# The choice of the first run's second tile moved beside projections, and the context's last projections moved behind V rows

**Trace summary.** One profiled execution on the slowest core, in us unless ns is written; L12 is line 12 of the kernel. 1 busy time (PEld: TensorE's weight loads), 2 busy tenths in 40 slices (PEclk: granted clock), 3 DMA queues, 4 the chain that ended last, 5 costly groups with the idle time before them and its releaser, 6 DMA issues.

```text
span 3760.8 us, 31121 instructions
## 1 busy us (share of the span) xinstructions
PE 2767.8 (74%) x10826; PEld 1548.4 (41%) x10826; DVE 2216.8 (59%) x4294; ACT 588.9 (16%) x1409; POOL 1697.6 (45%) x1556
## 2 busy tenths in 40 slices
PE   5899986348798788797247772989899920677389
PEld 3557485224553334647123220434466620332133
DVE  2321269987576898736979448233611399944732
ACT  1210010011421220001001110221400100111021
POOL 0000025456474568603575777750000057577776
PEclk8999998569898899999578996999999965899799
DMA  6654479999898889957798999984144589999999
GB/s 214 235 202 152 145 269 390 399 310 362 299 336 318 307 274 398 390 194 281 226 399 316 378 409 407 377 324 145 46 140 140 175 262 347 330 364 405 410 384 367
DMA packets 402342, 1111.92 MB, mean 296 GB/s; under 512 B 37139, under 2 KB 91603, under 8 KB 401420
## 3 DMA queue, kind: packets, MB, share of 16 engines
q0 software_dynamic: 223024, 811.71, 57.5%
q1 hardware_dynamic: 179164, 298.22, 22.6%
HBM read 1105.52 MB, written 4.29 MB: 295 GB/s over the span
## 4 chain that ended last, share of the span: by engine, by line
PE 48%; DVE 16%; DMA 14%; POOL 13%; issue 7%; ACT 2%; SPq 0%; DVEq 0%; ACTq 0%; POOLq 0%
PE PS L472 30%; PE PS L540 15%; POOL ring L1052 13%; DVE ring L1419 5%; DMA ring<-in_peer_v,eidx 4%; DMA ring<-in_peer_u,eidx 3%; DMA wring<-in_w_in 3%; DMA wring<-in_w_mod 2%; DVE acc L1425 1%; DVE work L1498 1%; ACT work L1067 1%; PE PS L561 1%; DVE work L1504 1%; DVE work L1914 1%; DVE work L1911 1%
## 5 line engine op out<-in xcount | busy, mean ns | idle before, releaser
L1052 POOL DMA_INDIRECT ring<-in_peer_u,eidx x768 | 856.4, 1115 | 1502.9 <-DVE work L1910 487.8
L540 PE MATMUL PS<-ring,diag 128*128 128x512 f32 x1984 | 918.7, 610 | 519.5 <-ACT diag L1092 411.4
L1419 DVE SCALAR_TENSOR_TENSOR ring<-ring,xn_peer 128x1024 f32<-128x1024 f32 x768 | 932.6, 1220 | 323.5 <-DMA ring<-in_peer_u,eidx 314.3
L1052 POOL DMA_INDIRECT ring<-in_peer_v,eidx x768 | 831.2, 1082 | 401.5 <-issue 166.4
L540 PEld LDWEIGHTS PS<-ring,diag 128*128 128x128 f32 x1984 | 366.9, 193 | 1048.3 <-ACT diag L1092 611.2
L472 PE MATMUL PS<-wring,xnT 128*128 128x512 f32 (+2 forms) x1728 | 736.4, 588 | 22.0 <-issue 12.8
L1425 DVE SCALAR_TENSOR_TENSOR acc<-ring,small,acc 128x1024 f32<-128x1024 f32 x268 | 343.8, 1283 | 296.7 <-DMA ring<-in_peer_v,eidx 286.1
L472 PE MATMUL PS<-xnT,wring 128*128 128x128 f32 (+1 forms) x2896 | 488.1, 331 | 38.8 <-DMA wring<-in_w_in 25.1
L472 PEld LDWEIGHTS PS<-wring,xnT 128*128 128x128 f32 x1728 | 329.9, 194 | 420.8 <-issue 412.2
L472 PEld LDWEIGHTS PS<-xnT,wring 128*128 128x128 f32 x2896 | 442.0, 195 | 84.3 <-DMA wring<-in_w_in 28.8
L1067 ACT ACTIVATE work<-PS 128x512 f32<-128x512 f32 (+5 forms) x377 | 188.2, 528 | 1074.6 <-PE PS L472 756.9
(11 more groups left out here) (169 smaller groups left out, 1557.2 us busy)
## 6 DMA issues: line engine op xcount, KB each, us to landing
wring<-in_w_in SPq DMA_DIRECT2D x128, 1024.0 KB, 7.5
wring<-in_w_mod SPq DMA_DIRECT2D x48, 1024.0 KB, 13.6
wring<-in_peer_wq SPq DMA_DIRECT2D x24, 1024.0 KB, 7.2
wring<-in_ab_w_in SPq DMA_DIRECT2D x13, 1024.0 KB, 22.5
wring<-in_conv_out_w SPq DMA_DIRECT2D x12, 1024.0 KB, 5.4
wring<-in_w_out SPq DMA_DIRECT2D x12, 1024.0 KB, 7.3
ring<-in_peer_u,eidx POOLq DMA_INDIRECT x768, 6.6
ring<-in_peer_v,eidx POOLq DMA_INDIRECT x768, 6.5
```

What stands on the lines that cost most here:

```text
L540: ins = pe.matmul(PS[:, b + c, :], diag[:, state["summed"] % ND, :], ring[:, m % NG, 512 * c:512 * c + 512], start=(k == SUMS[r, t][0]), s ...
L1052: pool.indirect_dma_start(ring[:, m % NG, :], None, tables[kind], bass.IndirectOffsetOnAxis(ap=eidx[:, r % 2, t, k:k + 1], axis=0))\
L1419: v.scalar_tensor_tensor(out=slot, in0=slot, scalar=1.0, in1=xn_peer[:, t, :], op0=ALU.mult, op1=ALU.mult, accum_out=hid[:, t, k:k + 1]).t ...
```

**Starting point.**

| | before |
|---|---|
| median of 3 runs | 3775.24 us (3775.1 to 3783.32) |
| profiled execution: its time, its span | 3762.57 us, 3760.8 us |
| TensorE busy | 2767.8 us (74%) |
| VectorE busy | 2216.8 us (59%) |
| GpSimd busy | 1697.6 us (45%) |
| ScalarE busy | 588.9 us (16%) |
| HBM read | 1105.52 MB, 295 GB/s over the span |
| chain that ended last | PE 48%, DVE 16%, DMA 14%, POOL 13%, issue 7%, ACT 2% |

**Computes.**

```
x = x + ab(rmsnorm(x)); x = x + c(rmsnorm(x)); x = rmsnorm(x)   # first block
for l in 0, 1:                                             # second block
    # the context runs too: wholly in layer 0, in layer 1 only its keys and values
    h  = h + mod[2] * mixer(h, context)                    # attention, pooling, conv, gates
    xn = modulate(rms_norm(h))
    s  = (xn @ w_q) . sub_keys           # 8 heads x 2 halves x 128 scores per token
    eidx, gate = top 16 of the 16 x 16 best sums           # the choice: 128 experts a token
    hid = gelu(xn . u_emb[eidx])                           # 128 U rows a token
    h  = h + mod[5] * sum(gate * hid * v_emb[eidx])        # 128 V rows a token
```

**Change tried.** In run 0 tile 1's experts are chosen in attention "ab"'s output part, two groups before the gate and two after it, instead of right behind tile 0's; the choice has scratch tiles of its own there. Gelu and gate scaling of each tile are now done in one place (`weigh`). The first 80 V rows of tile 0 come in one piece; of tile 1's U rows, 96 follow them and the last 32 alternate with the last 48 V rows in mixer 1's attention, which takes 3 rows on VectorE and 2 on TensorE in each unit (2 and 1 before). In run 1, run 3's projections come after tile 0's V rows are summed and 80 U rows of tile 1 are done, instead of before them; during them TensorE rotates over banks 0 to 3. The diff shows the settings and the order of the rows first, then TensorE, then VectorE.

```diff
-PER_PRODUCT = {"ab": 6, "c": 6, "m1": 5, "m3": 16}
+PER_PRODUCT = {"ab": 6, "c": 6, "m1": 5, "m3": 12}
-ROWS_PER_UNIT = {"ab": 5, "c": 5, 1: 3}
-SUMS_PER_UNIT = {"ab": 2, "c": 2, 1: 1}
+ROWS_PER_UNIT = {"ab": 5, "c": 5, 1: 5}
+SUMS_PER_UNIT = {"ab": 2, "c": 2, 1: 2}
...
-TURN_AT = {"ab": (0, 0), "heads 1": (0, 1)}
+TURN_AT = {"ab": (0, 0), "attention 1": (0, 1)}
...
-        U1_EARLY = 50
+        U1_EARLY = NSEL - 32
         items(0, "u", 0)
-        items(0, "v", 0, 0, a)
+        items(0, "v", 0, 0, b)
         items(0, "u", 1, 0, U1_EARLY)
-        items(0, "v", 0, a, b)
-        items(0, "u", 1, U1_EARLY)
-        items(0, "v", 0, b)
+        for u in range(16):
+            for kind, t, k in (("v", 0, b + 3 * u), ("u", 1, U1_EARLY + 2 * u), ("v", 0, b + 3 * u + 1),
+                               ("u", 1, U1_EARLY + 2 * u + 1), ("v", 0, b + 3 * u + 2)):
+                items(0, kind, t, k, k + 1)
...
-            return t == 0 and (k % 5 in (1, 3) if k < b else (k - b) % 3 == 1)
+            return t == 0 and (k % 5 in (1, 3) if k < b else (k - b) % 3 < 2)
...
             peer_front(1)
+            sum_rows(len(SUMS[1, 0]))
+            state["banks"] = list(range(4))
             turn_norm(("m", 3))
             wait_norm(("m", 3))
             qkv(3, "kv")
-            for t in range(T):
-                sum_rows(len(SUMS[1, t]))
+            state["banks"] = list(range(8))
+            sum_rows(len(SUMS[1, 1]))
...
                 rows_upto(0, "v", 0, [k for k in OWN[0, 0] if k < a][-1])
-                pace("ab")
-                rows_free(0, "u", 1, U1_EARLY - 1)
+                for g in range(2):
+                    choose(0, 1, g)
                 silu_out("ab", ("z_ab",))
+                for g in range(2, GROUPS):
+                    choose(0, 1, g)
+                top_shift(0, 1)
...
-                pace("c")
                 turn_to_v("c")
...
-                rows_free(0, "u", 1, NSEL - 1)
+                rows_free(0, "u", 1, U1_EARLY - 1)
                 silu_out("c", ("z_c",))
...
                 if r == 1:
+                    rows_upto(0, "u", 1, U1_EARLY - 1)
                     rows_free(0, "v", 0, OWN[0, 0][-1])
...
-            for t in range(T):
-                choose_tile(0, t, norm_ab)
-            for t in range(T):
-                top_scale(0, t)
+            choose_tile(0, 0, norm_ab)
             first_block()
...
             choose_tile(1, 0)
-            top_scale(1, 0)
+            weigh(1, 0)
+            pace(None)
+            choose_tile(1, 1)
+            rows_upto(1, "u", 1, NSEL - 48 - 1)
+            rows_free(1, "u", 1, NSEL - 1)
             pace("m3")
             mixer(3, [("product", "xnT", ("m", 1), T - 1, 1)])
             pace(None)
-            gelu_first(1, 0)
-            gelu_last(1, 0)
-            choose_tile(1, 1)
             weigh(1, 1)
```

More of the change, by code:

```diff
@@ L287, in program, with __init__ @@
         SC = [wk(14336, 2048), wk(8192, 2048)]
[L288 to L291, removed]
+        class Choice:
+            def __init__(self, at):
+                self.tv, self.cand = wk(at, 2 * PEER_HEADS, TOPK), wk(at + 256, 256)
+                self.keyf, self.placef = wk(at + 512, 256), wk(at + 768, 2, NSEL)
+                self.pos_s = wk(at + 1024, 256).bitcast(U32).rearrange("p (a b) -> p a b", a=2)
+                self.key_u, self.pos_u = wk(at + 1280, 256).bitcast(U32), wk(at + 1536, 128).bitcast(U32)
+        CHOICE, CHOICE_AB = Choice(16384), Choice(3072)
         early = ring[:, :, :].rearrange("p n d -> p (n d)")
@@ L1100, in turn @@
                 if place in TURN_AT:
+                    top_exp(*TURN_AT[place])
                     gelu_exp(*TURN_AT[place])
@@ L1191, in first_block @@
                 modulation(1, 1)
-                top_exp(0, 0)
-                top_exp(0, 1)
                 turn("ab")
@@ L1382, in _ @@
             top_exp(1, 0)
-            mixer(3, [("experts", 1, 0, GROUPS - 1), ("h_peer", 0, T - 1)])
             gelu_exp(1, 0)
             diags(len(SUMS[1, 0]))
+            mixer(3, [("experts", 1, T - 1, GROUPS - 1), ("h_peer", 0, T - 1)])
             top_exp(1, 1)
@@ L1475, in gelu_first @@
                 p, rows_at["pace"] = rows_at["pace"], 0.0
-                rows_upto(r, "u", t, NSEL - 1)
+                if rows_at["next"] <= PLACE[r, "u", t, NSEL - 1]:
+                    rows_upto(r, "u", t, NSEL - 1)
                 v.wait_ge(slot_used, PLACE[r, "u", t, NSEL - 1] + 1)
@@ L1535, in turn_to_v @@
                 if place in TURN_AT:
-                    gelu_first(*TURN_AT[place])
-                    gelu_last(*TURN_AT[place])
+                    weigh(*TURN_AT[place])
             def rms_finish(dst, src, n, waits, tag_ms, rms):
@@ L1744, in first_block @@
                     D_(v.tensor_copy(kd[:, :, 64:96], many(C_LAT[:, t, 384:416], C_HEADS)), "ckT_tok", t)
-                rows_upto(0, "u", 1, U1_EARLY - 1)
-                pace(None)
                 rows_free(0, "v", 0, [k for k in OWN[0, 0] if k < b][-1])
@@ L1951, in choose @@
                 l, n = RUN[r][0], NSEL // GROUPS
+                c = CHOICE_AB if (r, t) == (0, 1) else CHOICE
+                TV, CAND, keyf, placef, pos_s, key_u, pos_u = c.tv, c.cand, c.keyf, c.placef, c.pos_s, c.key_u, c.pos_u
                 top, at_n, at_k = pick[:, t, :], slice(n * g, n * g + n), slice(2 * n * g, 2 * n * g + 2 * n)
```

**Estimate beforehand.** It took a stream of 512 KB expert rows and weights to bound the kernel. Terms -12 - 3 + 20 + 25 - 15 gave +15, taken as +8 since some rows fall into waits: 3783 us, range 3742 to 3814.

**After the run.** Change in run time: +1.7%.

| | before | after |
|---|---|---|
| median of 10 runs | 3783.84 us (3775.1 to 3803.61) | 3847.08 us (3839.8 to 3868.25) |
| ratio, 95% interval | | 1.0168 (1.0142 to 1.0194) |
| profiled execution: its time, its span | 3762.57 us, 3760.8 us | 3852.2 us, 3850.4 us |

The change makes the kernel 63 us slower. The two profiled spans differ by 90 us, more than the medians; 17 of these arise behind 2540 us of the trace before, in code that the change leaves alone. They are not the change's: behind that point the profiled execution of the kernel before was quicker by 12 us or more than that of every other kernel shown here, those with run 1 as before among them.

What follows compares the result with a forecast made beforehand.

Steps and rivals of the forecast that it cites:

- Attention ab about 12 us earlier: Run 0, before attention ab: taking tile 1's choice out frees VectorE more than the queue, so ab starts about 12 us earlier.
- The choice nearly free beside the projections: Run 0, z and output projections of ab: two groups take about 28 us beside about 30 per projection, nearly free.
- -3 us: Second term of the forecast's sum, -12 - 3 + 20 + 25 - 15; no step is named for it.
- Eighteen more rows ahead of mixer 1's attention, +20: Run 0, before mixer 1's attention: 18 of the 50 displaced U rows at about 1.25 us each, plus 20 us.
- One more row on each engine in 16 units, +25: Mixer 1's attention: 32 U rows add 1.3 us to each 5.8 us unit; plus 21 us, 25 with TensorE close behind.
- Run 1, -15: Second run: tile 0's sums start sooner, but the pause before tile 1's sums grows; minus 15 us net.
- a gain of 42 us before tile 0's V sums: Second run: VectorE goes straight through the U rows, so the sums start about 42 us sooner than at 1994 us.
- 28 us more in the pause behind them: Second run, before tile 1's sums: projections, 48 U rows and 8 MB of weights fill about 95 us instead of 67.

**Why the prediction was wrong.**

The forecast was 3783 us, 8 us slower than the 3775 known then, with a range up to 3814. The change took 3847.08 us against 3783.84, 63 us slower. The side was right, but only just: 0.42 stood for slower and 0.34 for faster. The main cause is that work was taken from a stretch where it cost nothing and put where it costs its full length. In run 0, tile 1's choice lengthens the two stages beside the output projections by 22 us, and the U rows that had to come later add 36; nothing is gained in front to pay for this. With the change's part in run 0 alone the kernel took 3838.59 us, 1.2 per cent (about 45 us) more than the kernel before measured beside it.

- **Attention ab about 12 us earlier: wrong, it starts when it did.** The forecast said itself that the DMA engines were full there, and then still granted a gain from freeing VectorE. VectorE's busy share fell from 48.5 to 30.8 us of 50, and the DMA engines moved 401 instead of 399 GB/s. The last U row of tile 0 was indeed done 12.6 us sooner, but the faster gathers took a larger part of the stream, the modulation's weights landed in 24.9 instead of 16.1 us, and TensorE's modulation ended at 797.5 instead of 773.9 us. The attention stands behind both: its first V row is summed at 803.5 us, before at 804.9. The forecast had not counted the modulation as a second thing to wait for.
- **The choice nearly free beside the projections: wrong.** The sum has -3 us where this step belongs and does not say from what. The forecast priced two groups of the choice at 28 us, against projections of about 30, from a stretch in which rows and choice were mixed: the rows of that stretch show between two and three groups, three were counted, so a tile came out at 53 us. Alone, two groups take 38.4 us beside a projection of 27.7. Twice TensorE waits, 15.8 and 14.9 us, and the two stages grow by 14.4 and 8.1 us. With the choice alone put back in front of attention ab, the two stages of the kernel with run 0's part fell from 92.6 to 66.5 us and its time from 3838.59 to 3816.59 us; with half of it put back, only the stage of that half recovered (32.1 us, the other 45.4).
- **Eighteen more rows ahead of mixer 1's attention, +20 (at 1.25 us each they are 22.5): right.** The projections, norms and turns there took 6.6 us longer and the wait for the first V row 9.0, together 15.6; in traces with other parts of the change undone it is 18 to 19.
- **One more row on each engine in 16 units, +25: near.** The attention grew by 19.9 us; a unit went from 5.8 to 6.99 us. VectorE's and TensorE's rows overlap, so no extra 4 us for TensorE came. What the forecast left out is the other end: without the 50 rows that moved away, the stretch up to attention c is 6.0 us shorter. With only the rows of run 0 moved, and the choice and run 1 as before, the kernel took 3816.59 us, 0.59 per cent (0.30 to 0.88) or 22 us more than the kernel before.
- **Run 1, -15: wrong, and by the most.** The forecast was a gain of 42 us before tile 0's V sums less 28 us more in the pause behind them. It gave no row for the 42; the gain was 23.5 us (31 with run 1's part alone). In the stretch up to these sums VectorE lost 14.5 us of work and kept 21 of its 30 idle us, and 42 would have needed nearly all of them. The pause was to grow from 67 to about 95 us, and the weights' bytes were counted in that; it grew to 102 or 103. What the forecast lacked there is a hole worth some 11 us, in which VectorE's norms for the context let the gathers run dry. Tile 0's V rows beside the choice and tile 1's U rows also took 10.5 us longer in the profiled execution of the change; neither the kernel with run 1's part alone nor the change with the choice in front shows more than 3 us of that, so it is not put down to the change. Run 1's part alone measured 0.23 per cent slower (-0.09 to 0.54): a loss of some 9 us is likely and zero is not excluded.

So the sum of -12 - 3 + 20 + 25 - 15 reads, by this pair of traces, -1 + 17 + 16 + 20 + 23, where 17 is the late choice's 22.4 less the 6.0 of the rows that left and small change, and 23 holds the 10.5 us just named. The 8 us that were forecast instead of the sum's own 15, "since some of the 18 rows fall into waits", had no row behind them either. The step that failed is one assumption made three times: that freeing VectorE gains time, and that work with a projection beside it costs none.

By the times of whole kernels the parts are less sharp. The late choice costs 13 to 22 us, but in each pair of kernels that shows it the two intervals overlap; the later rows cost about 22; run 1's part costs 0.23 per cent by itself, 0.48 on top of run 0's part, and 0.75 on top of run 0's part with the choice in front, which is 9 to 28 us. What stays open is the exact size of run 1's part and whether it costs more beside run 0's, and the run-to-run scatter of the gathers, which no run here took apart.

**What to carry to other kernels.**

Before moving work off an engine that looks full, see whether the stream beside it is full too, and what else the next stage waits for: freeing 18 us of VectorE time in every 50, at 399 GB/s before and 401 after, brought the U rows 12.6 us forward and the modulation, for which the same stage waits, 24 us back. Work hidden behind another engine is free only up to that engine's length, so time it alone, not as the remainder of a mixed stretch (38 us against the 28 estimated). A projection that fits into an idle TensorE still brings its weights and its VectorE work: here 10 MB of a full stream, and 9 us of norms in which no slot of the gathers came free. Rows that ran beside waits have a price where they land: 50 rows shortened the stretch they left by 6 us and cost 36 us where they went.

**What the runs showed of the hardware that was not expected.**

When VectorE consumed rows faster under a full stream, the gathers' median landing time rose from 7.6 to 13.8 us and the weights' from 16.1 to 24.9, at 393 GB/s in all before and 401 after. In the four kernels that make both tiles' choices in front the gathers took 7.5 to 7.7 us and the weights 16.1 to 18.9; in the three that make none of tile 1's there, 11.7 to 13.8 and 19.4 to 24.9. So the effect on the weights varies much from execution to execution. U rows that pass with TensorE idle took 1.5 us each (42 rows in 64 us at 327 GB/s), although the same rows passed at 1.25 us elsewhere (40 gathers in 50 us at 406 GB/s); GpSimd was busy 51.36 us with 41 instructions in the slow stretch, 1.25 us each, and 38.42 us with 40 in the fast one, 0.96 us each. In the slow stretch the chain of waits lies on these instructions for 63 per cent of the time, so they set the pace there more than the bytes did. Why one gather instruction takes longer in one stretch than in another was not tried.
